# Mixed features loaded and split during the last input unit, residual rows loaded later

### What is the reference?

```python
z = h @ w_in                                   # 33 units of 128 columns
o = ...gated linear attention of 4 heads, normed...
o = o.reshape(B, L, GLA_WIDTH) * jax.nn.silu(g.astype(f32))
y_pool = jnp.einsum('blgc,gcd->blgd', pooled, w_pool).reshape(B, L, POOL_WIDTH)
y_pool = y_pool * pool_scale.astype(f32)
mixed = jnp.concatenate([o, y_pool], axis=-1).astype(h.dtype)
m = mixed @ w_out                              # (640, 2048) @ (2048, 2048)
x = layer_norm(ALPHA * x + g1 * m, ln1_g, ln1_b)
```

### What does the change do?

Loads of mixed features wait for their own tile in HBM instead of for all of them. The last input unit takes its four quarters of features in the order in which the output projection will write over them (2, 3, 0, 1), and a new semaphore last_part tells VectorE when a quarter is free. The load of the residual rows (u_acc, 5 MB) and of the first gates moves from behind feature 1 to behind feature 9 and weight unit N_IN+3.

```diff
@@ load_mix
             if i >= 2:
                 sp.wait_ge(mix_split, i - 1)
+            key = ("g", kt // 2, kt % 2) if kt < 8 else ("y", kt // 2 - 4, kt % 2)
+            at = STAGE_AT[key]
+            sp.wait_ge(spilled[at % 2], 16 * spills_before(at + 1, at % 2))
+            if kt < 8:
+                sp.wait_ge(o_out, 16 * (kt // 2 + 1))
             sp.dma_start(lo(base, T), mix_d[kt]).then_inc(mix_in[i % 2], 16)
@@ sync
         sp.wait_ge(pooled, 8)
         for x, k in USES["poolmm", 3, 0]:
             sp.wait_ge(filled[x], k + 1)
-        for x in range(2):
-            sp.wait_ge(spilled[x], 16 * n_out[x])
-        sp.wait_ge(o_out, 16 * HEADS)
-        sp.wait_ge(row_out, 16 * 8)
-        sp.wait_ge(state_out, 16 * 2 * HEADS)
         load_mix(0)
         load_mix(1)
-        for x in range(2):
-            sp.wait_ge(drained[x], FILLS[x])
-        sp.dma_start(u_acc, x_all.rearrange("(t p) c -> p t c", p=P)).then_inc(u_in, 16)
-        load_gates(0)
         for i in range(2, N_OUT):
             for m in range(4 * i - 6, min(4 * i - 2, KT)):
                 load_mix(m)
             load_unit(N_IN + i, w_out_v[i // 4, KG_ORDER[i % 4]])
+            if i == 3:
+                for x in range(2):
+                    sp.wait_ge(spilled[x], 16 * n_out[x])
+                    sp.wait_ge(drained[x], FILLS[x])
+                sp.wait_ge(o_out, 16 * HEADS)
+                sp.wait_ge(row_out, 16 * 8)
+                sp.wait_ge(state_out, 16 * 2 * HEADS)
+                sp.dma_start(u_acc, x_all.rearrange("(t p) c -> p t c", p=P)).then_inc(u_in, 16)
+                load_gates(0)
             if i == 5:
                 sp.wait_ge(mix_split, KT)
@@ vector
         n_in = [0, 0]
         split_rest(N_IN + 1)
-        dve.wait_ge(unit_used, N_IN)
         for i in range(KT):
             kt = KG_ORDER[i // 4] * 4 + i % 4
+            if i == KT - 4:
+                dve.wait_ge(unit_used, N_IN)
+            elif i % 4 == 0:
+                dve.wait_ge(last_part, i // 4 + 1)
             base = W_MIX + (i % 2) * 2 * T
@@ main_part
+            part = KG_ORDER[b] if n == N_IN - 1 else b
             for half in range(2):
-                for k in range(4 * b, 4 * b + 4):
+                for k in range(4 * part, 4 * part + 4):
+                    first, last = b == 0 and k % 4 == 0, b == 3 and k % 4 == 3
...
-                    mm(out, wh, xh, start=k == 0, stop=False)
+                    mm(out, wh, xh, start=first, stop=False)
                     mm(out, wh, xl, start=False, stop=False)
-                    ins = mm(out, wl, xh, start=False, stop=k == KT - 1)
+                    ins = mm(out, wl, xh, start=False, stop=last)
             if b == 3:
                 ins.then_inc(unit_used, 1)
+            elif n == N_IN - 1:
+                ins.then_inc(last_part, 1)
```

More of the change, by code:

```diff
@@ L379, in backbone @@
     pool_in = sem("pool_in")
+    last_part = sem("last_part")
     ada_in = [sem(f"ada_in{i}") for i in range(RING)]
@@ L1355, in main_part @@
                         pe.wait_ge(h_split, k + 1)
-                    if n >= 2 and k == 0:
+                    if n >= 2 and first:
                         i = 2 * (n - 2) + half
                         pe.wait_ge(zin_evac, 1 if i < 2 else 2 if i == 2 else 3 + (i - 3) // 2)
-                    mm(out, wh, xh, start=k == 0, stop=False)
+                    mm(out, wh, xh, start=first, stop=False)
                     mm(out, wh, xl, start=False, stop=False)
-                    ins = mm(out, wl, xh, start=False, stop=k == KT - 1)
+                    ins = mm(out, wl, xh, start=False, stop=last)
             if b == 3:
                 ins.then_inc(unit_used, 1)
+            elif n == N_IN - 1:
+                ins.then_inc(last_part, 1)
         def first_cols(i):
```

### What did one profiled run look like?

How to read it: one execution, slowest core, us unless ns; L and a number is a source line. 1 busy time by engine, 2 the same in 40 slices (tenths; PEclk the granted TensorE clock), 3 DMA queues, 4 the chain that set the end, 5 groups by cost and what they waited for, 6 DMA issues and landing times.

```text
span 3020.0 us, 37685 instructions
## 1 busy us (share of the span) xinstructions
PE 2849.6 (94%) x17296; PEld 2571.9 (85%) x17296; DVE 796.7 (26%) x863; ACT 754.5 (25%) x727; POOL 616.0 (20%) x139
## 2 busy tenths in 40 slices
PE   5898999999969958999999999999999999999995
PEld 3577878789958848999999999999999988888884
DVE  4222232236636535000000000000000135344445
ACT  5222323232221163111111111111111232323233
POOL 0000000000000002333333333333333333333331
PEclk8899999999989978999999999999999999999998
DMA  9864655521364311222222222222222555554542
GB/s 334 308 214 152 206 195 195 194 91 64 111 221 135 101 56 61 83 84 92 83 90 86 83 96 81 85 96 79 89 92 79 180 199 176 180 185 171 188 160 109
DMA packets 147730, 414.00 MB, mean 137 GB/s; under 512 B 7772, under 2 KB 10212, under 8 KB 129652
## 3 DMA queue, kind: packets, MB, share of 16 engines
q1 hardware_dynamic: 145268, 406.35, 38.8%
q10 hardware_dynamic: 2304, 5.24, 0.5%
HBM read 382.96 MB, written 28.61 MB: 136 GB/s over the span
## 4 chain that ended last, share of the span: by engine, by line
PE 89%; DVE 4%; ACT 3%; DMA 3%; issue 1%; SPq 0%; ACTq 0%; DVEq 0%
PE ps L1416 41%; PE ps L1635 7%; PE ps L1633 7%; PE ps L1634 7%; PE ps L1359 5%; PE ps L1360 4%; PE ps L1361 4%; PE ps L1421 4%; PE ps L1341 3%; PE ps L1571 2%; PE ps L1572 2%; PE ps L1573 2%; DMA low<-w_ada 1%; ACT low L884 1%; DMA low<-mixed_scratch 1%
## 5 line engine op out<-in xcount | busy, mean ns | idle before, releaser
L654 POOL TENSOR_TENSOR w_lo<-raw_w,w_hi 128x2048 fp32r<-128x2048 f32 x132 | 613.9, 4651 | 1726.8 <-ACT w_hi L673 1726.8
L673 ACT ACTIVATE w_hi<-raw_w 128x2048 fp32r<-128x2048 f32 x181 | 346.9, 1916 | 1609.4 <-PE ps L1416 1040.2
L1416 PE MATMUL ps<-x_hi,w_hi 128*128 128x320 f32 x2816 | 643.3, 310 | 4.7 <-DVE x_lo L1242 4.7
L1416 PE MATMUL ps<-x_hi,w_lo 128*128 128x320 f32 x2816 | 643.1, 310 | 0.0
L1416 PE MATMUL ps<-x_lo,w_hi 128*128 128x320 f32 x2816 | 643.1, 310 | 0.0
L1416 PEld LDWEIGHTS ps<-x_hi,w_hi 128*128 128x128 f32 x2816 | 471.5, 188 | 4.9 <-DVE x_lo L1242 4.9
L1416 PEld LDWEIGHTS ps<-x_hi,w_lo 128*128 128x128 f32 x2816 | 471.4, 188 | 0.0
L1416 PEld LDWEIGHTS ps<-x_lo,w_hi 128*128 128x128 f32 x2816 | 471.3, 188 | 0.0
L1359 PE MATMUL ps<-x_hi,w_hi 128*128 128x320 f32 x1056 | 343.6, 325 | 5.4 <-DVE x_lo L1001 3.8
L1635 PE MATMUL ps<-w_hi,x_lo 128*128 128x512 f32 x880 | 342.6, 389 | 0.0
L1633 PE MATMUL ps<-w_hi,x_hi 128*128 128x512 f32 x880 | 342.6, 389 | 0.0
(11 more groups left out here) (147 smaller groups left out, 2033.8 us busy)
## 6 DMA issues: line engine op xcount, KB each, us to landing
raw_w<-w_gu_b SPq DMA_DIRECT2D x88, 1024.0 KB, 5.2
low<-w_ada SPq DMA_DIRECT2D x60, 1024.0 KB, 5.4
low<-hidden_scratch SPq DMA_DIRECT2D x44, 1280.0 KB, 6.0
raw_w<-w_down SPq DMA_DIRECT2D x44, 1024.0 KB, 5.1
raw_w<-w_in_b SPq DMA_DIRECT2D x33, 1024.0 KB, 7.3
high<-w_ada SPq DMA_DIRECT2D x22, 1024.0 KB, 5.3
raw_w<-w_out SPq DMA_DIRECT2D x16, 1024.0 KB, 5.0
first_ring<-w_ada SPq DMA_DIRECT2D x14, 1024.0 KB, 9.3
```

What stands on the lines that cost most here:

```text
L654: nc.gpsimd.tensor_tensor(w_lo[:, s, :], raw_w[:, s, :], w_hi[:, s, :].bitcast(F32), ALU.subtract).then_inc(split_done, 1)
L673: nc.scalar.activation(w_hi[:, s, :], raw_w[:, s, :], ACT.Copy).then_inc(w_hi_done, 1)
L1416: ins = mm(ps[:, banks + half, 0:HALF], w, x[:, k, half * HALF:(half + 1) * HALF], start=begin, stop=end)
```

### What were the times without the change?

| | |
|---|---|
| time, median of 3 runs | 3020.45 us (3017.72 to 3021.79) |
| the profiled execution: time, span | 3021.84 us, 3020.0 us |
| TensorE (PE) busy | 2849.6 us, 94% of the span |
| VectorE (DVE) busy | 796.7 us, 26% |
| ScalarE (ACT) busy | 754.5 us, 25% |
| GpSimd (POOL) busy | 616.0 us, 20% |
| the chain that ended last | PE 89%, DVE 4%, ACT 3%, DMA 3%, issue 1% |
| TensorE waits for x_lo at the output projection | 26.1 us in 3 waits, the longest 18.1 us |

### Did it help?

Change in run time: +0.39%.

The changed kernel took 3031.32 us (median of 6 runs, 3028.84 to 3036.01), the kernel before 3020.03 us beside it (6 runs). The ratio is 1.0039 with a 95% interval of 1.0027 to 1.0052: slower by about 11 us. The profiled execution of the changed kernel has a span of 3030.0 us against 3020.0.

What follows compares the result with a forecast made beforehand. TensorE was taken to bound the kernel, starving after the last input unit for features VectorE splits. The split of unit N_IN+2 comes 11.3 us later and little is won back; taken as 9.5 us, giving 3030 us, range 3024 to 3037.

Steps and rivals of the forecast that it cites:

- features can't be split under the last input unit: VectorE, end of last input unit: split of N_IN+1 stays ahead of all features at 843.22; quarters bring next to nothing.
- feature 2 starts near 850, feature 7 ends near 864: VectorE's feature splits: feature 2 can start near 850 instead of 867.40, feature 7 ends near 864 instead of 886.27 less 5.37 idle.
- the first two output units gain some 17 us: TensorE, start of output projection: its first two output units gain some 17 us.
- the split of unit N_IN+2 begins near 897.6: VectorE, between features 7 and 8: this split begins near 897.6 instead of 886.27, 11.3 us later.
- the sum: Rows issued near 864: 5.9 plus 16.2 us give 886; normalisations and copy, 11.5 us, give 897.6, 11.3 us later.
- the shift passes to the end as it is: From 897.6 to the last split (912.80 before), features, loads and TensorE repeat what they did; 11.3 us passes on.
- little of it is won back: After the last split TensorE is the limit, so little of the 11.3 us returns; 9.5 us was taken.
- The way to the other side: Rows transfer beside other loads ends by 870, TensorE releases the split, 17 us largely survive: 3006 us; chance of faster 0.08.

### Why was the prediction right, and where its sum was off?

The main cause: the change moves the load of the 5 MB of residual rows from before the mixed features to behind feature 9 (of 0 to 15), and ScalarE's program has the normalisation of these rows in front of its copy of weight unit N_IN+2 (the third unit of the output projection), which VectorE in turn splits in front of features 8 to 15. VectorE stood still for 32.58 us in front of that split, where the kernel before had 5.37 us. With this move alone, in the kernel before, the kernel took 3031.43 us; with the move undone and all the rest of the change kept it took 3018.46 us; the full change took 3031.32 us and the kernel before 3020.03 us. With two of ScalarE's weight copies put in front of the rows, the changed kernel took 3017.10 us.

- The time. Forecast: 3030 us, slower, with 3024 to 3037 as range. Measured: 3031.32 us.
- The forecast that features can't be split under the last input unit, since VectorE has the split of unit N_IN+1, tied to that unit's end, ahead of them. Right: that split stayed (843.22 before, 843.09 after), and feature 0 began at 845.30. With the split moved behind feature 3, feature 0 began at 831.82 and the time fell from 3031.32 to 3021.63 us.
- The forecast that feature 2 starts near 850, feature 7 ends near 864 and the first two output units gain some 17 us. Right: 849.49, 862.4, and TensorE was done with the second output unit at 878.9 (a wait of 20.64 us followed, up to 899.51) instead of 897.9, a gain of 19.0 us. It is lost again to that wait.
- The forecast that the split of unit N_IN+2 begins near 897.6, behind the rows, their normalisation and a copy. It began at 894.95. The normalisations were sized well (10.03 us for five, and 1.92 for the copy), the transfer was not: the sum put a weight unit's 5.9 us and the rows' 16.2 us one after the other, and from the issue to the landing of the rows it took 19.1 us, 3.0 less. The shift of this split was 8.7 us, where the sum had 11.3.
- The forecast that from there on features, loads and TensorE repeat what they did, so that the shift passes to the end as it is. This missed in its size: the 8.7 us had become 10.0 at the end of unit N_IN+3 (ScalarE's copy at 935.66 instead of 925.63). In the kernel before, TensorE was still at work on the unit before when the features came, and was busy for 39.15 of the 39.36 us from the split at 886.27 to 925.63, all at granted clock 1.00; in the changed kernel it stood idle and waited for each of features 8 to 11. It took feature 11 at 908.18 instead of 899.70, 8.5 us later, and its ten matmuls from there on, at half clock, took 4.3 us instead of 2.3. A loss of some 0.5 us in front of feature 15, which the kernel before had at 913.68, fell away. Over the whole stretch TensorE idled 6.53 us more (22.90 to 29.43) and was busy 3.63 us longer for the same matmuls (59.51 to 63.14), with 15.1 us of its work at half clock instead of 9.0. The forecast had no term for the clock.
- The forecast that little of it is won back. Right: the shift was 10.0 us at the end of unit N_IN+3, and the spans differ by 10.0 us.
- The way to the other side, in which the rows travel beside the other loads and land by 870, did not come: they landed at 883.06.

That the forecast came so near is in part luck. Its sum had 2.6 us too much up to the split of unit N_IN+2 and 1.35 us too little behind it, which partly cancel, and from the sum of 11.3 us it took off 1.8 us without a row that sizes them.

The same stretch, from VectorE's split of unit N_IN+1 to the copy that the end of unit N_IN+3 releases, orders all kernels as their times do, but for differences under 2 us:

| kernel | median us | stretch us |
|---|---|---|
| before | 3020.03 | 82.41 |
| changed | 3031.32 | 92.57 |
| rows back at the old place | 3018.46 | 81.52 (842.24 to 923.76) |
| rows moved alone | 3031.43 | 93.27 (841.36 to 934.63) |
| ScalarE splits weights first | 3017.10 | 79.40 (839.79 to 919.19) |
| split of unit N_IN+1 behind feature 3 | 3021.63 | 82.32 (844.31 to 926.63) |

Left open: what the change is worth with the rows behind all features and both program orders mended was not tried. The three kernels without the loss differ from the kernel before by less than their intervals resolve.

### What carries over to other kernels?

Before a transfer is moved back, look on every engine for what stands in its program behind the wait for that transfer: here the wait for 5 MB and 10 us of work on them, needed only for the first residual sum, held a weight copy that does not depend on them, and through it half the features. Earlier loads bring little if the engine that takes them has an instruction ahead of them that is tied to the end of the old stage. And a wait that goes to TensorE should be priced with the slower restart behind it, set against the restarts that the old order had already: here 31 matmuls ran at half clock instead of 21.

### What did the runs show of the hardware?

- At a granted clock of 0.50, behind the long wait, a 512-column matmul starts 0.42 to 0.43 us after the one before it; at a granted clock of 1.00 a unit of 60 such matmuls takes 13.60 us (ScalarE's copies at 884.32 and 897.92), 0.227 us each. The Trainium skill, "TensorE: Matmul & The Clock Gate", section "Wait — 56ns, not 53.3ns?", gives 426.7 ns from start to start for back-to-back matmuls of 512 columns at 1.2 GHz, which the trace bears out, and 215.7 ns at 2.4 GHz, where this trace has 227 ns and decides.
- A load of a feature takes 3.3 us (median), but the ones issued from 868.65 on, behind the rows, in the kernel with two of ScalarE's weight copies put first were there at 887.60, 19 us later; the rows, issued at 861.18, had landed by 880.3. By the Trainium skill, "DMA: Bandwidth & Descriptors", section "Queues, rings and completion order", each DMA engine takes the descriptors of a ring in their order; this trace agrees.
